# A hybrid attention, recurrence and expert block: the scan's parameter chain moves from unit 0 to unit 5

## What was changed

The copy of the parameters out of PSUM stays behind the rotation of unit 0. The rest of `channel_params` on VectorE goes behind the rotation of unit 5, and the Exp that it waits for goes, on ScalarE, behind that unit's copy and weight split.

```diff
         DOT_UNITS = (6, 7, 8)
+        PARAM_UNIT = DOT_UNITS[0] - 1
...
             h_high(1)
             h_high(2)
-            act.wait_ge(par_sb, 2)
-            act.activation(spt[:, 0:RC], spt[:, 0:RC], ACT.Exp, scale=-1.0).then_inc(sp_exp, 1)
...
                 if t in (1, 2):
                     split_hi(act, w + 1, t - 1)
+                if u == PARAM_UNIT:
+                    act.wait_ge(par_sb, 2)
+                    act.activation(spt[:, 0:RC], spt[:, 0:RC], ACT.Exp, scale=-1.0).then_inc(sp_exp, 1)
...
             def channel_params():
-                dve.wait_ge(par_T, 1)
-                dve.tensor_copy(par, ps[7][:, 0:32]).then_inc(par_sb, 1)
                 dve.wait_ge(par_sb, 1)
...
                 if u == 0:
+                    dve.wait_ge(par_T, 1)
+                    dve.tensor_copy(par, ps[7][:, 0:32]).then_inc(par_sb, 1)
+                if u == PARAM_UNIT:
                     channel_params()
```

## The program it belongs to

```python
h = rms_norm(x, g_pre_mix) * (1 + scale1) + shift1          # 512 tokens x 1024
q, k, v, qi, ki, wi, xr, xg = jnp.split(h @ w_in, IN_OFFSETS, axis=-1)
q, k, qi, ki = rope(q), rope(k), rope(qi), rope(ki)
# sparse attention: index scores choose the keys
dots  = jnp.einsum('bqhd,bsd->bqhs', qi, ki) * (IDX_DIM ** -0.5)
score = jnp.einsum('bqh,bqhs->bqs', wi, jax.nn.relu(dots))
...
# recurrent branch: lam is a parameter of each channel
log_a = -RG_C * r * jax.nn.softplus(-lam)
a = jnp.exp(log_a)
b = jnp.sqrt(-jnp.expm1(2.0 * log_a)) * (i * xf)
...
# then w_out, a norm, and a mixture of 32 experts (top 2 in the top group)
```

## The kernel as it stood

| what | value |
|---|---|
| median of 3 runs | 663.41 us (663.28 to 663.88) |
| the profiled execution | 662.34 us, span 660.4 us |
| busy, of the span | PE 84%, DVE 52%, ACT 26%, POOL 25% |
| granted PE clock, 56 to 66 us, and 66 to 76 us | 1.00, 0.83 |
| end of unit 2's matmuls (chain that ended last) | 64.27 us (the last eight start at 63.41) |
| rotation 5 on VectorE | 89.94 to 91.96 us |
| ScalarE's split of K's first half | 90.88 to 92.79 us |
| the first five index dots of unit 6 | start at 92.64, 93.93, 95.22, 96.51 and 97.56 us |
| VectorE's chain, last operation (L1747) | 65.96 us, then rotation 1 at 66.04 |
| GpSimd's split during that chain (L459, 4 operations) | 59.68 to 64.69 us |
| PE busy, 76 to 134 us | all of it |

### Its profile

How to read it: one execution, slowest core, us unless ns; L and a number is a source line. 1 busy time by engine, 2 the same in 40 slices (tenths; PEclk the granted TensorE clock), 3 DMA queues, 4 the chain that set the end, 5 groups by cost and what they waited for, 6 DMA issues and landing times.

```text
span 660.4 us, 9155 instructions
## 1 busy us (share of the span) xinstructions
PE 553.1 (84%) x3239; PEld 367.9 (56%) x3239; DVE 344.9 (52%) x798; ACT 174.2 (26%) x328; POOL 167.8 (25%) x215
## 2 busy tenths in 40 slices
PE   0769899999999967999997699999898999988800
PEld 1357764466665644666885366666455666654400
DVE  2298646458999568765447323334233433333327
ACT  4143134321207577443474100000000000000123
POOL 1003333033416001940010452333222323331100
PEclk9969899999999998899997789999899999999965
DMA  8992300338683605303289659999999999999454
GB/s 356 389 347 57 115 13 0 128 128 324 240 323 133 255 1 217 128 8 80 80 329 424 237 193 386 368 379 383 381 404 403 403 403 381 397 394 403 162 225 165
DMA packets 41044, 167.48 MB, mean 254 GB/s; under 512 B 12132, under 2 KB 12164, under 8 KB 25904
## 3 DMA queue, kind: packets, MB, share of 16 engines
q1 hardware_dynamic: 34880, 156.42, 62.5%
q0 software_dynamic: 5984, 10.57, 4.7%
q10 hardware_dynamic: 144, 0.00, 0.0%
HBM read 162.69 MB, written 12.67 MB: 266 GB/s over the span
## 4 chain that ended last, share of the span: by engine, by line
PE 63%; DMA 17%; DVE 12%; issue 4%; ACT 3%; SPq 1%; POOLq 0%; DVEq 0%; POOL 0%; ACTq 0%
PE ps L1189 14%; DMA region_w<-in_w_up_dram 9%; PE ps L1208 7%; PE ps L1108 7%; PE ps L949 6%; DMA region_w<-in_w_ada_dram 5%; PE ps L912 4%; PE ps L1173 4%; PE ps L902 4%; PE ps L906 4%; PE ps L885 3%; PE ps L837 3%; PE ps L1197 2%; PE ps L1032 1%; PE ps L1004 1%
## 5 line engine op out<-in xcount | busy, mean ns | idle before, releaser
L1189 PE MATMUL ps<-region_w,region_y 128*64 128x256 f32 x736 | 88.8, 395 | 8.9 <-DMA region_w<-in_w_up_dram 7.2
L459 POOL TENSOR_TENSOR split_w<-region_w,split_w 128x512 fp32r<-128x512 f32 x40 | 52.3, 1338 | 159.3 <-ACT split_w L445 159.3
L1189 PEld LDWEIGHTS ps<-region_w,region_y 128*64 128x64 f32 x736 | 63.1, 143 | 40.5 <-issue 19.0
L1552 ACT ACTIVATE region_y<-ps 64x256 f32<-64x256 f32 x32 | 12.1, 377 | 247.2 <-PE ps L1189 247.2
L2082 DVE TENSOR_TENSOR region_y<-region_y,ps 64x256 f32<-64x256 f32 x32 | 13.5, 423 | 118.3 <-ACT region_y L1552 118.3
L774 POOL DMA_INDIRECT y_dram<-region_y,small x32 | 32.3, 1009 | 146.8 <-DVE region_y L2103 146.8
L1208 PE MATMUL ps<-region_w 128*64 128x512 f32 x176 | 42.6, 601 | 9.5 <-issue 8.6
L902 PE MATMUL ps<-split_w 128*128 128x512 f32 x128 | 36.3, 429 | 4.1 <-ACT split_w L1294 4.1
L1173 PEld LDWEIGHTS ps<-ident,region_t 64*128 64x128 f32 x256 | 30.6, 200 | 15.4 <-issue 15.4
L762 POOL DMA_INDIRECT region_t<-h_dram,small x32 | 31.5, 984 | 28.9 <-POOL small L759 27.7
L1173 PE MATMUL ps<-ident,region_t 64*128 64x64 f32 x256 | 35.0, 277 | 2.7 <-DMA region_t<-h_dram,small 2.7
(11 more groups left out here) (272 smaller groups left out, 946.0 us busy)
## 6 DMA issues: line engine op xcount, KB each, us to landing
region_w<-in_w_gate_dram SPq DMA_DIRECT2D x23, 1024.0 KB, 16.3
region_w<-in_w_up_dram SPq DMA_DIRECT2D x23, 1024.0 KB, 22.7
region_w<-in_w_down_dram SPq DMA_DIRECT2D x22, 1024.0 KB, 23.1
region_w<-in_w_ada_dram SPq DMA_DIRECT2D x16, 1024.0 KB, 6.1
region_w<-in_w_ada_dram SPq DMA_DIRECT2D x4, 2048.0 KB, 18.1
region_w<-in_w_in_dram SPq DMA_DIRECT2D x4, 2048.0 KB, 12.9
region_v<-in_w_down_dram SPq DMA_DIRECT2D x8, 1024.0 KB, 20.9
region_qk<-in_w_gate_dram SPq DMA_DIRECT2D x7, 1024.0 KB, 16.3
```

Source lines behind the costliest of these rows:

```text
L459: eng.tensor_tensor(lo[:, row, :], raw(w)[:, row, :], hi[:, row, :], ALU.subtract).then_inc(pchain, 1)
L1189: last = pe.matmul(ps[2 + j % 2][CAP * m:CAP * m + CAP, 0:FE], xgT[:, j % 2, k, :], (w_g, w_u)[m][:, k * FE:(k + 1) * FE], start=(k == 0), ...
```

## Forecast, written ahead of the run

The prediction took TensorE as the limit, with one hole after unit 2. Minus 5.7 plus 5.9 plus 1.9 made about 2 us slower: 665.4 us, range 661.8 to 668.0.

## Timing with the edit

Run time went up by 0.52%.

The changed kernel took 666.24 us (median of 11 runs, 664.60 to 670.57) against 662.96 us for the kernel before in the same comparison: ratio 1.0052, 95% interval 1.0031 to 1.0073, that is 2.1 to 4.8 us slower. The profiled execution took 664.60 us, its span is 662.7 us.

What follows compares the result with a forecast made beforehand.

Steps and rivals of the forecast that it cites:

- Removing the old hole gives back 5.7 us: TensorE after unit 2: moving the chain out of unit 0 removes the 3.68 us wait and slower restart, 5.7 us in all.
- The chain ends near 96.7 and holds the fifth dot until 97.7, a hole of 5.9 us: Unit 6: three chain operations slow in GpSimd's split, so TensorE's fifth dot, due at 91.8, waits 5.9 us.
- The lower pace costs another 1.9 us, as at the old hole: TensorE after the new hole in unit 6: restart at the lower pace costs 1.9 us (old hole's 5.7 less 3.8 idle).
- The total, about 2 us slower, 665.4 us: Whole kernel: minus 5.7 plus 5.9 plus 1.9, time moving with TensorE; slower by over 0.2% had chance 0.63.
- The forecast's way to the other side: Unit 6: one or two operations under GpSimd's split, or no lower-pace loss, hole under 4 us: 661.5 us; faster 0.15.

## Looking back

### Why the direction was right, and which term was mis-sized

**The main cause, outright.** Moving VectorE's parameter chain to just ahead of the index dots trades a wait of TensorE (a hole) of 3.68 us before unit 3 for one of 5.08 us in unit 6. The new hole is followed by about 11 us at 1.2 GHz, which cost 5.1 us, where the low clock behind the old one cost 1.9. By unit 12 the changed kernel is 4.6 us behind (103.96 against 99.37 us from unit 2's first matmul), and the time is 0.52% longer (0.31 to 0.73%). With the chain and its Exp one unit earlier still, in unit 4, both holes were gone, the clock never fell in the stretch, and the kernel took 654.03 us, 1.4% under the kernel before: the loss is the new hole and its low clock, not the move itself.

**Removing the old hole gives back 5.7 us: right.** The time from unit 2's first matmul to unit 6's fell from 33.08 to 27.49 us, by 5.6.

**The chain ends near 96.7 and holds the fifth dot until 97.7, a hole of 5.9 us: right in mechanism, slightly high.** It ended at 95.88, the dot started at 96.66, and the hole was 5.08 us. The path was the one forecast: ScalarE's weight split first, then the table load of 1.28 us, then the Exp, then VectorE's 24 operations, of which three took about 1.1 us beside GpSimd's split. (The forecast's own terms give a chain end of 96.5, not 96.7: 88.6 plus 8.9 less one slow operation's 1.0.) The forecast had three long operations at 1.2 us and the short ones at 0.2 us; two of the three were shorter (1.05, 0.98), and the first index sum took 0.35 us instead of 0.56. With GpSimd's split held back until the chain was done, all 24 were quick and the hole was 2.34 us, so 2.7 us of the hole were that collision. With the first three operations and the Exp left in unit 0 it was 4.09 us, with four slow operations instead of three, so a net 1.0 us was ScalarE. The rest is the chain's own length.

The Trainium skill, "SBUF — State Buffer", section "Who interferes with whom", says that VectorE and GpSimd share one pair of ports, held by one of them for a whole instruction. The trace agrees with that in where the slow operations lie: only within GpSimd's 4.96 us, and they are gone where its split is moved. The Trainium skill, "ScalarE: Activation LUTs", section "What ACT_TABLE_LOAD costs", gives a switch about 1283 ns for the load and 2.66 us with a drain. The trace agrees with the load (1.28 us) but not with the total: from the end of the split (86.81) to the start of the Exp (88.11) it took 1.30 us.

**The lower pace costs another 1.9 us, as at the old hole: the step that failed.** The forecast took the price of the low clock from the one hole that the trace showed. Measured, it was 5.1 us, and this term alone is 3.2 us off. It is not the length of the hole: a hole of 2.34 us in the same place cost 4.66 us of low clock, one of 4.09 cost 5.58, and one of 5.63 us in the old place, before unit 3, cost 2.27. As far as the traces tell, it is what TensorE does next. Behind the old hole stand transposes and plain matmuls; behind the new one index dots of 64 rows alternate with plain matmuls. With the hole kept at 5.5 us, eight plain matmuls, four transposes and eight plain matmuls ahead of the remaining dots brought the clock back in under 5 us. Eight plain matmuls alone and then the dots did not: the clock stayed low for over 9 us. In all seven traces with a hole the clock rose only in plain work, 2.5 to 4.6 us into it, and never among the dots. The times of the two orders do not add to this proof: both were level with the kernel before (ratios 1.0003, 0.9979 to 1.0027, and 1.0010, 0.9984 to 1.0035), and by an estimate from rows some 1.8 us of that is the order itself, as neighbouring dots overlap.

**The total, about 2 us slower, 665.4 us.** The measured difference of the medians is 3.3 us. The hole came out 0.8 us shorter, the low clock 3.2 us dearer, and 0.8 us of the delay was absorbed where the kernel before had waited 0.7 us for a weight load; what remains between the trace (3.8 us by the recurrent branch) and the medians lies within the spread of the runs. The forecast of 665.4 us came within 0.8 us of the measured 666.24 us in part by luck: by unit 12 the loss was 4.6 us and not 2.1, and the misses above and the kernel before, at 662.96 instead of 663.41 us, offset some of it. The forecast's way to the other side was a new hole under 4 us, or dots and matmuls that lose nothing by the lower pace. Neither came. A shorter hole would not have been enough either: with one of 2.34 us the kernel stood at a ratio of 1.0024 (0.9991 to 1.0058), not faster.

**Left open.** What sets the moment at which the clock falls: it was 1.1 to 3.6 us after TensorE stopped, and in the run with the hole of 2.34 us, 3.4 us after it, which was 1.1 us after the restart. Also open is how much of the recovery depends on where in time a hole lies. The two orders after the hole were profiled once each.

### What to carry to other kernels

A small linked chain costs where the next thing that TensorE needs stands behind it on the same in-order engine. Put it where the follower has slack: units without dots, a free ScalarE and an idle GpSimd made the same chain free here, and one unit's difference was worth 12 us between the medians (666.24 against 654.03, with the kernel before at 662.96 and 662.43 beside them). By unit 12 the traces show 10.2 us of it (103.96 against 93.77 us from unit 2). Price a hole as idle time plus the low clock after it, and take the second part from a restart before the same kind of work, not from any restart. Before moving a chain beside another engine's work, lay both engines' timelines over each other at the new place.

### What the runs showed of the hardware that was not expected

- The clock after a hole. TensorE's granted clock was 0.50 or 1.00 outside of transitions. It rose 9 to 12 us after the restart in four runs where index dots followed soon (holes of 5.08, 2.34, 4.09 and 5.50 us) and 3.3 to 4.6 us after it in three where only transposes and plain matmuls did (3.68, 5.63 and 5.51 us). With no hole the same dots ran at 1.00. The Trainium skill, "TensorE: Matmul & The Clock Gate", section "Part 1: The HAM clock gate", says that the low level, 1.2 GHz, is the default and activity releases it to 2.4 GHz, with no levels between; the trace agrees with the two levels.
- A clock that falls under load. With a hole of only 2.34 us TensorE restarted at full clock at 93.31 and dropped to half at 94.4 us, while it was busy.
- Neighbouring dots. Two index dots on different halves of the rows, issued side by side, took 0.70 us together at full clock, and the pair behind them 0.97 us; one dot between plain matmuls took 0.63 us until the next matmul could start.
- A reciprocal untouched. In GpSimd's split the one reciprocal of 128x4 took 0.18 us, between neighbours of the same size at 1.05 and 0.98 us.
